# Half of a width-31 convolution's channels on GpSimd from the third panel on, and the second panel's keys projected earlier

### What is the reference?

```python
def rmsnorm(x, g):
    return x * lax.rsqrt(jnp.mean(x * x, axis=-1, keepdims=True) + EPS) * g

def conformer_conv(a_val, a_gate, conv_w, conv_b, ln_g, ln_b):
    h = a_val * jax.nn.sigmoid(a_gate)
    h = causal_dwconv(h, conv_w, conv_b)        # width 31, one filter per channel
    h = layernorm(h, ln_g, ln_b)
    return jax.nn.silu(h)

# stick-breaking attention, strictly causal
log_1m_beta = jnp.where(mask, -jax.nn.softplus(z), 0.0)
log_a = -jax.nn.softplus(-z) + lax.cumsum(log_1m_beta, axis=3, reverse=True) - log_1m_beta
a = jnp.where(mask, jnp.exp(log_a), 0.0)        # times v

for l in range(2):
    p = rmsnorm(x, g_mix[l]) @ w_in[l]
    y = concat(_rms(conformer_conv(...)), _rms(chunked_sgu(...)), _rms(attention(...))) * g_out[l]
    x = x + y @ w_out[l]
    h = rmsnorm(x, g_ffn[l])
    up = causal_dwconv(h @ w_up[l], ffn_conv_w[l], ffn_conv_b[l])   # width 3
    gate, val = jnp.split(up, 2, axis=-1)
    x = x + (jax.nn.silu(gate) * val) @ w_down[l]
```

### Which lines change?

From panel 2 on, group 1 of the convolution's channels goes to GpSimd, tap 0 excepted: each tap is a multiply into a scratch tile `ct` and an add into `acc`, with a semaphore of its own (`cg`). VectorE then does group 0 alone, 24 of its taps in the section and 7 in the window. Panel 1's keys and values (`inb` 4 to 15) are projected during panel 0's attention, for which the norm of panel 1 is done in slots 0 to 4. The tiles of constants shrink: one tile of ones, whose scale moves into the activation that follows; TensorE's first wait is for one constant tile in place of three, and the parameter vectors are loaded after all of X. Matmul groups that may run while attention is open take their banks from 5 to 7.

```diff
@@ -59,14 +59,25 @@
 DN_POS = {mp: n + 1 for n, mp in enumerate(DN_ORDER)}


+
+INB_ORDER = [list(range(16)) for i in range(8)]
+INB_ORDER[1] = list(range(4, 16)) + list(range(4))
+INB_POS = [{g: n + 1 for n, g in enumerate(o)} for o in INB_ORDER]
+
+
 def rests(g):

     i = max(j for j in range(8) if SBASE[j] <= max(g, 0))
     return g - 4 * i - (g - SBASE[i]) // (4 * (i % 4 + 1))

...
+
+
 def make_steps():
     steps = []
+    sec = {}

     def add(*s):
         steps.append(s)
@@ -78,6 +89,18 @@
         add("mu", i, n)
         if n >= 2 and slot(i, n - 2)[4]:
             add("ao", i, slot(i, n - 2)[0])
+
+    def sec_steps(a, n):
+
+        for t in range(n):
+            k = sec.get(a, 0)
+            sec[a] = k + 1
+            if a < K_SPLIT:
+                add("cv", a, k)
+            else:
+                add("cv", a, 2 * k, 0)
+                add("cv", a, 2 * k + 1, 0)
+                add("cv", a, k, 1)

     def inout(a, o, f):
...
@@ -110,8 +133,7 @@
             for m in range(8):
                 add("fs", f, m)
         if o is not None and a is not None:
-            for t in range(3):
-                add("cv", a, t)
+            sec_steps(a, 3)
         if a is not None and o is None:
             add("setup", 0)
             for t in range(4):
...
                     add("vn", a, m - 1)
                 if a is not None and m in (5, 6, 7):
-                    add("cv", a, m - 2)
+                    sec_steps(a, 1)
             add("n2q", o, 7)
...
+            ks = INB_ORDER[a][2:] if a != 1 else [2, 3]
         if o is not None:
             add("n2m", o)
...
@@ -153,11 +176,11 @@
             add("ev", a, 1)
             add("sgq", a, 0)
             add("sgq", a, 1)
-            for k in range(2, 16):
+            for k in ks:
                 add("inb", a, k)
                 if o is None and k >= 3:
                     add("cv", a, k + 1)
-                if k == 7:
+                if k == (7 if a != 1 else 3):
                     add("sgm", a)
                     add("ev", a, k)
                     add("sgx", a)
@@ -166,7 +189,9 @@
                 else:
                     add("ev", a, k)
                 if o is not None and 8 <= k < 14:
-                    add("cv", a, k - 2)
+                    sec_steps(a, 1)
+            if a == 1:
+                sec_steps(a, 6)

     def chain(i):
...
         done_s = 0
         done_k = 12
+        done_0 = N_SEC if a is not None and a >= K_SPLIT else 12
         early = a is not None and a % 4 >= 2
         head = chain(a)[:6] if early else []
         tail = chain(a)[6:] if early else chain(a) if a is not None else []
         k_up = 31 if early else 12 + (5, 8)[a % 4] if a is not None else 0
+        if a is not None and a >= K_SPLIT and not early:
+            k_up = 25
+        k0_in = done_0
+        k0_up = 31 if early else k_up if a is not None and a < K_SPLIT else N_SEC
         for u in range(44):
             add("up", i, u)
             todo = []
             while a is not None and done_k < 31 and 12 + (k_up - 12) * (u + 1) // (37 if early else 44) > done_k:
-                todo += [("cv", a, done_k, 0), ("cv", a, done_k, 1)]
+                add("cv", a, done_k, 1)
                 done_k += 1
+            while a is not None and done_0 < k0_up and k0_in + (k0_up - k0_in) * (u + 1) // (37 if early else 44) > done_0:
+                todo.append(("cv", a, done_0, 0))
+                done_0 += 1
             if n_up * (u + 1) // 44 > done_s:
                 slot_steps(a, done_s, todo[:1])
                 todo = todo[1:]
@@ -227,8 +260,11 @@
                     add("fq", i, m)
             todo = []
             while a is not None and done_k < 31 and k_up + (31 - k_up) * (n + 1) // 13 > done_k:
-                todo += [("cv", a, done_k, 0), ("cv", a, done_k, 1)]
+                add("cv", a, done_k, 1)
                 done_k += 1
+            while a is not None and done_0 < 31 and k0_up + (31 - k0_up) * (n + 1) // 13 > done_0:
+                todo.append(("cv", a, done_0, 0))
+                done_0 += 1
             if x is not None and 4 <= n < 12:
                 todo.append(("n1s", x, n - 4))
...
@@ -268,13 +304,17 @@
             while k < 17 + n + 1 and k < 31:
                 add("cv", 0, k)
                 k += 1
-        if n < 8:
-            add("n1q", 1, n)
-        elif n == 8:
+        if n < 4:
+            add("n1q", 1, 2 * n)
+            add("n1q", 1, 2 * n + 1)
+        elif n == 4:
             add("n1m", 1)
             add("n1r", 1)
-        elif n < 17:
-            add("n1s", 1, n - 9)
+            for m in range(8):
+                add("n1s", 1, m)
+        elif n >= 6:
+            add("inb", 1, n - 2)
+            add("ev", 1, n - 2)
     for s in chain(0):
         add(*s)
...
@@ -410,20 +452,20 @@
             _last[4] = ("ao", 4 * _i + slot(_i, _k - 2)[0] + 1)
             _age[4] = _n
     elif _s[0] in _free_run or _s[0] in ("n1m", "cm", "cvm", "crm", "am", "fm", "up") or (_s[0] == "dn" and _s[3] == 0):
-        _c = min(range(8) if _s[0] in _free_run else (5, 6, 7), key=lambda b: (_age[b], b))
+        _c = min(range(8) if _s[0] in _free_run and not _open else (5, 6, 7), key=lambda b: (_age[b], b))
         _key = _s[:3] if _s[0] in ("ina", "inb", "out", "up", "dn", "mx") else _s[:2]
         BANK[_key] = _c
         BANK_WAIT[_key] = [_last[_c]]
         _last[_c] = bank_free(_s)
         _age[_c] = STEPS.index(("dn", _s[1], _s[2], 3)) if _s[0] == "dn" else _n

-SEMS = ("cst pv mk wl "
+SEMS = ("cst cs2 pv mk wl "
         "w0 w1 w2 w3 w4 w5 wc0 wc1 wc2 wc3 wc4 wc5 ws0 ws1 ws2 ws3 ws4 ws5 xr0 xr1 xr2 xr3 x0 x1 x2 x3 x4 x5 x6 x7 "
         "st0 st1 st2 st3 st4 st5 st6 st7 ca0 ca1 ca2 ca3 "
         "m1 pa pb po up dn z su sr av m2 mx ms mc mv mr ma mf wr "
         "s1 l1 r1 l2 r2 th gv gu ev s2 cs lv rv si cq lr rr sq ls rs lg gr la ra ha t0 sl e1 e2 ln lf rf "
         "h1 hi gl bs ba vn mt yb ys xo h2 t1 t2 xd fx cv cd cm cy mu ao ya hw wm bb "
-        "cp aq pr gc vc c0 c1 c2 co fq").split()
+        "cg cx cp aq pr gc vc c0 c1 c2 co fq").split()
...
@@ -434,8 +476,8 @@
     sgw_d = nc.dram_tensor("sgw", [L, 128, 4, 128], F32, kind="ExternalInput").ap()
     bsx_d = nc.dram_tensor("bsx", [L, 128, 2, 128], F32, kind="ExternalInput").ap()
     pv_d = nc.dram_tensor("pv", [L, 128, NPV], F32, kind="ExternalInput").ap()
-    cb_d = nc.dram_tensor("cb", [128, 640], BF16, kind="ExternalInput").ap()
-    ch_d = nc.dram_tensor("ch", [128, 320], F16, kind="ExternalInput").ap()
+    cb_d = nc.dram_tensor("cb", [128, 384], BF16, kind="ExternalInput").ap()
+    ch_d = nc.dram_tensor("ch", [128, 256], F16, kind="ExternalInput").ap()
     cf_d = nc.dram_tensor("cf", [128, 256], F32, kind="ExternalInput").ap()
     out_d = nc.dram_tensor("out", [4, 8, 128, 512], F32, kind="ExternalOutput").ap()
...
-    on1024 = cb[:, 256:384]
-    on512 = cb[:, 384:512]
-    on256 = cb[:, 512:640]
+    ones = cb[:, 256:384]
     tri = ch[:, 0:128]
     upper = ch[:, 128:256]
-    on1 = ch[:, 256:320]

     ps = nc.alloc_psum_tensor("ps", [128, 8, 512], F32)
...
@@ -527,10 +567,10 @@
                 e.dma_start(out=X[:, m, :], in_=x_d[0, m]).then_inc(sm["x%d" % m], 16)
                 if m == 3:
                     e.dma_start(out=cb[:, :], in_=cb_d).then_inc(sm["cst"], 16)
-                    for l in range(L):
-                        e.dma_start(out=pvt[l][:, :], in_=pv_d[l]).then_inc(sm["pv"], 16)
-            e.dma_start(out=ch[:, :], in_=ch_d).then_inc(sm["cst"], 16)
-            e.dma_start(out=ones32[:, :], in_=cf_d[:, 0:128]).then_inc(sm["cst"], 16)
+            for l in range(L):
+                e.dma_start(out=pvt[l][:, :], in_=pv_d[l]).then_inc(sm["pv"], 16)
+            e.dma_start(out=ch[:, :], in_=ch_d).then_inc(sm["cs2"], 16)
+            e.dma_start(out=ones32[:, :], in_=cf_d[:, 0:128]).then_inc(sm["cs2"], 16)
             e.dma_start(out=trm[:, :], in_=cf_d[:, 128:256]).then_inc(sm["mk"], 16)
             for l in range(L):
                 e.dma_start(out=wtmp[:, l], in_=sgw_d[l]).then_inc(sm["mk"], 16)
@@ -645,6 +685,13 @@
                         e.wait_ge(sm["dn"], 32 * i)
                     e.tensor_tensor(out=actb[:, 2 * qd:2 * qd + 2, :], in0=G2[qd % 4][:, :, :], in1=V2[qd % 3][:, :, :],
                                     op=ALU.mult).then_inc(sm["pr"], 1)
+                elif k == "cv" and i >= K_SPLIT and s[3] == 1 and s[2] > 0:
+                    t = s[2]
+                    e.wait_ge(sm["cg"], 31 * i + t)
+                    e.tensor_scalar_mul(out=ct[:, :], in0=hc[:, 1, t:t + 512],
+                                        scalar1=pvc(i, PV_CW + 31 + t)).then_inc(sm["cx"], 1)
+                    e.wait_ge(sm["cx"], 30 * (i - K_SPLIT) + t)
+                    e.tensor_tensor(out=acc[:, 1, :], in0=acc[:, 1, :], in1=ct[:, :], op=ALU.add).then_inc(sm["cg"], 1)
                 elif k == "cs":
                     e.wait_ge(sm["po"], 8 * i)
...
@@ -691,18 +738,19 @@
```

(77 more changed lines are left out.)

### What does the profiler show before the change?

One profiled execution on the slowest core, in us unless ns is written; L12 is line 12 of the kernel. 1 busy time (PEld: TensorE's weight loads), 2 busy tenths in 40 slices (PEclk: granted clock), 3 DMA queues, 4 the chain that ended last, 5 costly groups with the idle time before them and its releaser, 6 DMA issues.

```text
span 2376.8 us, 37695 instructions; the slowest of 8 cores (2356.4 to 2376.8 us)
## 1 busy us (share of the span) xinstructions
PE 2021.1 (85%) x9560; PEld 814.6 (34%) x9560; DVE 1573.8 (66%) x2422; ACT 1526.9 (64%) x2189; POOL 472.2 (20%) x497
## 2 busy tenths in 40 slices
PE   2769878988789988799888988899778998889898
PEld 1325332443224422234433533334222342223343
DVE  1757776588644878555886677758875487754583
ACT  1454775557776688894445467665768659889351
POOL 0010341012310023300241022211231101221032
PEclk9769998999899988899999999999998999889899
DMA  8628987744456434366676533344222351112443
GB/s 199 153 54 181 222 170 165 211 124 125 99 138 177 146 98 116 84 165 190 158 168 164 182 107 98 101 139 170 89 68 86 102 195 65 59 37 68 142 142 116
DMA packets 107052, 313.24 MB, mean 132 GB/s; under 512 B 12320, under 2 KB 13344, under 8 KB 106272
## 3 DMA queue, kind: packets, MB, share of 16 engines
q1 hardware_dynamic: 95904, 261.54, 34.2%
q0 software_dynamic: 10944, 49.29, 13.8%
HBM read 318.64 MB, written 66.06 MB: 162 GB/s over the span
## 4 chain that ended last, share of the span: by engine, by line
PE 50%; ACT 20%; DVE 13%; issue 13%; DMA 2%; POOL 1%; ACTq 1%; DVEq 0%; SPq 0%; POOLq 0%
PE ps L870 13%; PE ps L883 8%; PE ps L741 5%; PE ps L851 5%; ACT e L1001 4%; ACT sp L1016 4%; PE ps L730 4%; ACT L900 3%; PE ps L799 3%; ACT f L1007 3%; DVE acc L1234 3%; PE ps L790 2%; DVE e L1202 2%; PE ps L778 2%; DVE f L1211 2%
## 5 line engine op out<-in xcount | busy, mean ns | idle before, releaser
L870 PE MATMUL ps<-hT,W 128*128 128x512 bf16 x2816 | 680.1, 396 | 99.7 <-DVE G L1279 70.6
L870 PEld LDWEIGHTS ps<-hT,W 128*128 128x128 bf16 x2816 | 270.4, 101 | 467.1 <-issue 200.1
L1001 ACT ACTIVATE e<-ps 128x1024 bf16<-128x1024 f32 (+2 forms) x320 | 285.4, 892 | 160.6 <-PE ps L783 83.1
L1016 ACT ACTIVATE sp<-e 128x1024 f16<-128x1024 bf16 (+2 forms) x320 | 297.2, 929 | 141.8 <-DVE e L1202 132.2
L1202 DVE TENSOR_SCALAR e<-e 128x1024 bf16<-128x1024 bf16 (+2 forms) x320 | 171.4, 536 | 297.3 <-ACT e L1001 296.9
L1234 DVE SCALAR_TENSOR_TENSOR acc<-hc,pv,acc 128x512 f32<-128x512 f32 x480 | 365.2, 800 | 0.1
L883 PE MATMUL ps<-actb,W 128*128 128x512 bf16 x1408 | 354.7, 395 | 0.9 <-POOL actb L646 0.9
L1007 ACT ACTIVATE f<-ps 128x1024 bf16<-128x1024 f32 (+2 forms) x320 | 286.1, 894 | 30.6 <-PE ps L799 28.7
L1211 DVE TENSOR_TENSOR f<-e,f 128x1024 bf16<-128x1024 bf16 (+2 forms) x320 | 216.2, 676 | 107.7 <-ACT f L1007 105.1
L646 POOL TENSOR_TENSOR actb<-G,V 128x1024 bf16<-128x1024 f32 x88 | 208.0, 2381 | 328.2 <-ACT G L1102 325.9
L799 PE MATMUL ps<-sp,chs 128*128 128x512 f16 (+3 forms) x640 | 183.3, 370 | 86.6 <-ACT sp L1016 85.4
(11 more groups left out here) (108 smaller groups left out, 2082.1 us busy)
## 6 DMA issues: line engine op xcount, KB each, us to landing
W<-wb SPq DMA_DIRECT2D x252, 512.0 KB, 3.7
W<-wb SPq DMA_DIRECT2D x112, 352.0 KB, 3.1
xr<-xs SPq DMA_DIRECT2D x96, 256.0 KB, 3.6
W<-w POOLq DMA_DIRECT2D x36, 512.0 KB, 10.0
xr<-x SPq DMA_DIRECT2D x72, 256.0 KB, 4.5
wb<-W SPq DMA_DIRECT2D x36, 512.0 KB, 9.8
wb<-w POOLq DMA_DIRECT2D x36, 512.0 KB, 7.2
xs<-X SPq DMA_DIRECT2D x32, 256.0 KB, 5.0
```

The costliest lines, as they stand in the source:

```text
L870: ins = e.matmul(ps[:, b, :], lhsT=wt[:, 256 * kk + c:256 * kk + c + 128], rhs=hT2[:, kk, :], start=kk == 0, stop=kk == 7)
L1001: e.activation(out=ee[g % 3][:, :, c0:512], in_=ps[:, 0:2, c0:512], func=AF.Exp).then_inc(sm["e1"], 1)
L1016: e.activation(out=sp[g % 2][:, :, c0:512], in_=ee[g % 3][:, :, c0:512], func=AF.Ln, bias=1.0).then_inc(sm["ln"], 1)
```

### How long did it take before?

| | |
|---|---|
| time, median of 3 runs | 2379.55 us (2377.48 to 2382.32) |
| the profiled execution's own time | 2378.37 us |
| its span on the slowest core | 2376.8 us |
| TensorE busy | 2021.1 us (85%) |
| VectorE busy | 1573.8 us (66%) |
| ScalarE busy | 1526.9 us (64%) |
| GpSimd busy | 472.2 us (20%) |
| granted TensorE clock, mean of that core | 0.926 |
| taps of the width-31 convolution (line 1234) | 480, 365.2 us, mean 800 ns |

### What was predicted before the run?

Sections were taken as bound by TensorE, windows by the attention's round trip over ScalarE and VectorE. 2379.5 + 30 - 4 - 4 gave about 2402 us, range 2350 to 2445.

### Did it help?

Slower: a run takes 1.9% more time than it did.

The changed kernel takes 2424.8 us, the kernel before 2380.1 us (medians of six runs each); the ratio is 1.0186, with a 95% interval of 1.0168 to 1.0205. By this ratio it is 44 us slower, where 22 us were forecast.

What follows compares the result with a forecast made beforehand.

Steps and rivals of the forecast that it cites:

- the direction: Whole kernel: slower by over 0.2%, given a chance of 0.61, against 0.31 for faster and 0.08 for within 0.2%.
- collisions on VectorE against taps saved there: Per panel, section and window: collisions of 18 us and 8 us on VectorE against 20 us of taps saved.
- VectorE waits for the GpSimd operation in flight: VectorE operations on two SBUF tensors, or bf16 ones, wait for GpSimd's current operation; 25 collisions of 0.7 us per section, 12 more per window.
- GpSimd's operation costs 1.05 us, 63 us a panel: GpSimd's convolution taps: 60 added operations per panel at 1.05 us, 63 us where GpSimd has about 61.
- GpSimd's lateness: GpSimd's taps are tied only to each other and stream through the whole section; the sum has no term for lateness.
- The section is where it streams and costs: Each panel's section: GpSimd streams throughout, 18 us of collisions there against 8 us in the window.
- Six panels end 5 us later each, +30: VectorE enters each window some 10 us late and regains most; six panels end about 5 us later each, +30.
- The start gains 4 us: Kernel start: TensorE's first matmul waited 33.91 us for the last constant; its 3.56 us now overlap the squares, -4.
- Panel 1's keys projected during panel 0's attention: -4 net: First attention phase: some 14 us of panel 1's matmuls move in, VectorE's taps hold the next window, the phase grows; -4 net.

Runs made afterwards that it cites:

- the fills: Changed kernel with each GpSimd tap replaced by five zero fills of the scratch tile and an 8-column add: 2383.6 and 2380.3 us.
- short taps: Changed kernel with GpSimd's 360 tap operations cut from 512 to 8 columns, order and semaphores kept: 2334.5 and 2334.4 us.
- idle GpSimd stream: Kernel with all taps on VectorE, plus 22 unused 512-column GpSimd operations in each section of panels 2 to 7: 2386.6 us.

### Why the direction was right and the size was not

The split of the convolution's taps between VectorE and GpSimd is the cause: with all taps on VectorE and everything else of the change kept, the kernel took 2371.3 us, so the split costs 53 us. It has three parts. Taking 180 taps off VectorE was worth 37 us (with GpSimd's taps cut to 8 columns: 2334.5 us). Doing them on GpSimd cost 90 us: 43 because VectorE's operations on two SBUF tensors wait while GpSimd reads, and 47 that stay when GpSimd only fills a tile for about as long (2383.6 and 2380.3 us). The two last figures rest on that one substitute, so their border is rough.

The forecast reckoned the split as collisions on VectorE against taps saved there, 30 us slower in all. That account alone comes to 43 - 37 = 6 us. It is 16 us if what the fills cost in the three odd panels, 5 us, where nobody waits for GpSimd's taps, is taken as collisions and counted in all six. The remaining 37 to 47 us, of GpSimd's occupation, stand nowhere in its sum. So the direction came out right in part by luck: most of the loss has a cause that the forecast left out.

- "VectorE waits for the GpSimd operation in flight": right. VectorE's busy time was 1446.2 us with short taps and 1574.1 with real ones, 128 us of waiting on 180 taps fewer. The forecast had 26 us a panel; 128 / 6 is 21. The Trainium skill, in "SBUF — State Buffer", section "Who interferes with whom", says that a VectorE instruction with two SBUF inputs contends with one of GpSimd that reads SBUF, not with one that only writes; the fills agree, with 772 ns per tap of VectorE against 970.
- "GpSimd's operation costs 1.05 us, 63 us a panel": wrong in size. The 1.05 us were those of a square of 128x512. The multiply by a per-partition scalar took a mean of 1.74 us, the add 1.34, so 92 us a panel. Even undisturbed they were 1.57 and 1.27: the multiply was never a 1.05 us operation. With the 61 us that GpSimd had in a panel already, it has 2.5 times the work. What a tap of 2.1 us would have cost was not tried.
- GpSimd's lateness, put at nothing: the step that failed most. The forecast had GpSimd's taps "tied to nothing but each other". But GpSimd works through its list in order, and the small corrections that the gate's activation waits for, and the last tap itself, stand behind taps. In panel 4 a tap's add, then the correction (line 674), then the gate:

```profile
1193.84 1.26 POOL L694 TENSOR_TENSOR acc<-acc,ct 128x512 f32<-128x512 f32 x1
1195.06 0.20 POOL L674 TENSOR_TENSOR G<-G,corr 128x4 f32<-128x4 f32 x1
...
1195.36 2.00 ACT L1154 ACTIVATE G<-G 128x1024 f32<-128x1024 f32 x2 [3.13 <-POOL G L674]
```

  The waits of the kernel after, in panel 2 and in panel 6 (the convolution's mean waits for the last tap), and in panel 4 (the gate waits for its correction):

```profile
PE ps L875 <- POOL acc L694: 5.8, 1, 5.8
...
PE ps L875 <- POOL acc L694: 5.7, 1, 5.7
...
ACT G L1154 <- POOL G L674: 14.7, 4, 7.5
```

  Of the 14.7 us, 4.9 are no loss by the taps: with short taps the gate waits that long too, once, and 4.7 us in the kernel before. Panel 4's stretch is the shortest of the six, and it has the largest loss of all with real taps against short ones, 21.5 us. Panels 3, 5 and 7 have no such wait and lose 9.4, 10.9 and 14.0 us (in the medians of the cores 9.1, 10.7 and 12.5, and panel 4 21.6). With fills they lose 1.4, 0.9 and 2.4, so nearly all of it is what the collisions do by themselves.
- "The section is where it streams and costs": half right. VectorE's last twelve taps there did go from 8.03 to 14.73 us (10.15 with short taps), and its window work began 6.7 us late, where 10 were forecast. But with only the section's taps whole on GpSimd, and those of the windows cut to 8 columns, the kernel took 2366 us, 32 above short taps; the windows hold 58 us. The forecast put 18 of its 26 us of collisions into the section; of VectorE's growth, 64 us came from the section's taps and 64 from the windows'.
- "Six panels end 5 us later each, +30": measured +53, by the terms above.
- "The start gains 4 us", as TensorE waits for one tile of constants and not three: right; the first input projection began at 40.60 us, not 44.67.
- "Panel 1's keys projected during panel 0's attention: -4 net": wrong in sign. With them back in the section the kernel was 4 us faster (2367.2 against 2371.3). Panel 1's norm, now in one block on VectorE, held TensorE for 8.00 us: 5.6 of scalings, 2.3 of waiting for a ring of four buffers. That the phase grows was said; it grew by 10.5 us and the next window gave back 4.5.
- Not foreseen: with the split and the early keys both gone, the kernel is still 0.65% faster than before (2367.2 us, ratio 0.9935), of which the start explains 4 us. Its cause is open. The new place of group 1's tap, ahead of the attention slot, is one candidate, the new choice of banks another; neither was tried alone.

The start and the unforeseen gain together, some -13 us, the keys' +4 and the split's +53 make the 44. As the two gains and the keys were forecast at -8 and came to -9, nearly the whole miss is in the split.

### What carries over to other kernels?

Before work goes to GpSimd, price it with the very operation that will run there, and count what its SBUF reads take from VectorE: here every microsecond saved on VectorE came back as waiting. Then look at what else is in GpSimd's queue, since added work makes its small operations late for whoever waits on them. And when a norm is moved into one block, look at what is queued behind that block, and at the ring of buffers it reads.

### What did the runs show of the hardware?

- GpSimd, 128x512 fp32: multiply by a per-partition scalar 1.57 us undisturbed, add of two tensors 1.27, fill 0.53; with 8 columns the multiply still took a mean of 0.44 us and the add 0.29 (medians 0.31 and 0.20).
- Beside GpSimd's fills VectorE's taps, on two SBUF tensors, took 772 ns as with short taps (779), beside real taps 970; its bf16 clamp took 667 ns beside fills and 592 beside short taps.
- Twelve VectorE taps of 128x512 took 8.03 us when two accumulators alternate and 10.15 us as one dependent chain.
- With an idle GpSimd stream in the sections VectorE was busy 59 us longer, and the kernel took 15 us more: three quarters of the growth did not reach the end.
